# Loading a neighbourhood-attention bias table by DMA, and moving two kinds of elementwise work off GpSimd

## The chip, the cores and the metric

One NeuronCore of a Trainium2 chip runs the whole layer. Its engines are TensorE (PE; PEld is its weight load), VectorE (DVE), ScalarE (ACT), GpSimd (POOL), and SyncE (SP), which here only issues DMA transfers. The metric is device microseconds of one execution. Before the change the median of three runs is 1003.7 us (1003.62 to 1004.75).

## The reference

The input is 1024 tokens of width 1024, all float32. The layer has two halves, and the change touches the first and what hands over to the second:

```
mod = silu(c) @ w_ada + b_ada            -> shift, scale, gate for either half
h   = rmsnorm(x) * (1 + scale_a) + shift_a
q, k, v = h @ w_in                        # two head groups, A and B
A: 8 heads, neighbourhood attention over the 16 x 64 token grid:
   logits = q.k / 8 + rpb[head, dr, dc]   only keys in the 8 x 16 window are seen
B: 8 query heads on 2 key heads, +-128 tokens, rotary positions, a sink logit per head
mix = concat(rmsnorm(A), rmsnorm(B)) @ w_out
x   = x + gate_a * rmsnorm(mix)
h   = rmsnorm(x) * (1 + scale_f) + shift_f
x   = x + gate_f * rmsnorm(MoE(h))        # 4 groups of 8 experts, top 2 in the best group
```

## The kernel before

The kernel writes out every engine's program by hand. All waits are on semaphores, so each engine runs its own list in order, and a wait holds all that stands behind it on that engine or DMA queue.

The stages are: load and normalise x; the q/k/v projections in nine column chunks (n = 0 to 8); attention; the output projection with the residual and the routing logits; the routing tables; the expert loop; the sum at the end. Matrix products of weights are made exact by splitting each float32 operand into a rounded part (`wh`, `woh`, `mh`, type float32r) and the rest (`wl`, `wol`, `ml`), with three products for each pair.

Beside the projections, DVE accumulates the modulation rows into `mods` (line 986). Eight products with ones (`mod_sums`, line 456) sum them over partitions into PSUM, and DVE copies each half row back to `mods` (line 1020, semaphore `mod_ok`). Later POOL multiplies rows 0, 2 and 3 of `mods` by the three learned gains, in six halves (`gained`, line 1380). The gains arrive through one 512-wide buffer, `grow`, so each load on SP (line 320) waits until POOL has used the one before. Row 3 goes into `gfin`, which lies over B's value tile and is written only after B is over.

Attention is 64 steps, `s`. A step is one block of 128 queries for a pair of heads `p`. Steps 0 to 31 are group B (4 pairs x 8 blocks), and steps 32 to 63 are group A (4 pairs x 8 blocks `a`). The blocks of A have six kinds of window (`na_kind`) of 264 to 384 keys. In a step:

- PE forms the logits (`qk`, line 491), two steps ahead of the rest; PE later turns the weights (`turn_weights`, line 500) and multiplies by v (`weigh`, line 516).
- DVE adds bias and mask and takes the row minimum of the negated logits (`scores`, line 1041, PSUM and SBUF in); takes the reciprocal of the row sums (`invert`, line 1048); scales the weights in place in SBUF (`normed`, line 1053, semaphores `norm_a`, `norm_b`); and copies the output (`o_copy`, line 1066). Its order is `scores(s+1,0)`, `invert(s)`, `scores(s+1,1)`, `normed(s,0)`, `normed(s,1)`, `o_copy(s-2)`.
- ACT does exp with the row sum (`weights(s+1)`, line 768) and then copies the turned weights out of PSUM (`turned(s)`, line 778).
- POOL puts the sinks beside the scores of B (`sinks_in`, line 1373); ACT's exp waits for that.

For A, POOL forms the table `biasf` that `scores` adds: for each pair of heads 12 adds (`na_bias_part`, line 1365) of a bias piece from `rpbm` and a mask piece from `nmask`. The 12 of pair 0 stand in POOL's program among the sinks of steps 8 to 19, four of the `gained` at steps 22 to 25. After B follow the last two `gained`, the 12 adds of pair 1, the conversion of W_out's chunks 0 and 1 (`out_weights`: a rounding copy, line 1386, and a subtraction, line 1388), the adds of pairs 2 and 3 (each waits for DVE to be done with that piece of the pair before), and the conversion of chunk 2. Chunk 3 is converted after attention by ACT (line 807) and DVE (line 1096).

SP's list around it: `w_in` chunk 7, the 2 MB table `rpbm`, `w_in` chunk 8, the mask, 16 loads of v into `vwin` (line 329), the six loads of `grow`, W_out chunks 0 and 1 (line 334), the router, W_out chunks 2 and 3 (line 339), and the x tiles of the output projection.

Of the kernel before, what the change touches and what calls it, by code (L numbers as in the profile page):

```python
# [22 lines left out]
P = 128  # L23
# [78 lines left out]

def build(nc, x, consts, vecs, b_rows, g_rows, na_bias, na_mask, sinks, w_mix_ada, w_ada, w_in, w_out, w_router, w_gu, w_down, out):
    BASE = 16512
# [4 lines left out]
    with ExitStack() as ctx:  # L109
        def sem(name):  # L110
            return ctx.enter_context(nc.semaphore(name))
# [30 lines left out]

        rpbm = sbt("rpbm", [P, 8, 512], F32, 10)
        vwin = sbt("vwin", [P, 4, 4, 512], F32, 26)
        ot = sbt("ot", [P, K, S], F32, 58)
        biasf = sbt("biasf", [P, 2 * NA_AT[6]], F32, 90)
        nmask = sbt("nmask", [P, NA_AT[6]], F32, 104.5)
        pb = [[sbt(f"pb{j}{i}", [P, 385], F32, 111.75 + 1.5625 * (3 * j + i)) for i in range(3)] for j in range(2)]
        pt = [[sbt(f"pt{j}{i}", [P, 384], F32, 121.125 + 1.5 * (2 * j + i)) for i in range(2)] for j in range(2)]
        asm = sbt("asm", [P, 32], F32, 9.8125)  # L150
        grow = sbt("grow", [P, 512], F32, 127.25)
        gfin = sbt("gfin", [P, D], F32, 202)
# [65 lines left out]
        adaC_in, mods_zero, brow_in, v_saved = [sem(f"adaC_in{i}") for i in range(2)], sem("mods_zero"), sem("brow_in"), sem("v_saved")  # L218
        vwin_in, rpbm_in, mask_in, grow_in, g_used, bias_ok = (sem(n) for n in ("vwin_in", "rpbm_in", "mask_in", "grow_in", "g_used", "bias_ok"))
        sink_ok, inv_ok, norm_a, norm_b = (sem(n) for n in ("sink_ok", "inv_ok", "norm_a", "norm_b"))  # L220
# [47 lines left out]
        def _(sp):  # L268
# [40 lines left out]
            for n in range(13, N_ADA):  # L309
                next_ada(n)  # L310
            next_win(7)
            sp.wait_ge(v_saved, 16)
            sp.dma_start(rpbm[:, :, :], na_bias).then_inc(rpbm_in, 16)
            next_win(8)

            def next_row(n):

                if n >= 1:
                    sp.wait_ge(g_used, n)
                sp.dma_start(grow[:, :], g_rows[n // 2:n // 2 + 1, 512 * (n % 2):512 * (n % 2) + 512].broadcast_to([P, 512])).then_inc(grow_in, 16)  # L320

            sp.wait_ge(adaC_used, N_ADA)
            sp.wait_ge(proj_mm, 56)
            sp.dma_start(nmask[:, :], na_mask).then_inc(mask_in, 16)
            v_rows = v_dram.rearrange("(r c) d -> r c d", c=GRID_W)
            for ct in range(4):
                cols, first = NA_KEYS[na_kind(ct)][1], na_place(ct)[1]
                for c in range(4):
                    sp.dma_start(vwin[0:4 * cols, ct, c, :], v_rows[4 * c:4 * c + 4, first:first + cols, :]).then_inc(vwin_in, 16)
            for n in range(6):  # L330
                next_row(n)
            sp.wait_ge(qk_mm, STEPS)
            for n in range(2):
                sp.dma_start(wof[n][:, :, :], w_out[n]).then_inc(wout_in[n], 16)
            sp.wait_ge(g_used, 6)
            sp.dma_start(wrt[:, :, :], w_router).then_inc(router_in, 16)
            sp.wait_ge(qk_mm, STEPS + 32)
            for n in range(2, 4):
                sp.dma_start(wof[n][:, :, :], w_out[n]).then_inc(wout_in[n], 16)

            for t in range(T):
                if t == 0:
                    sp.wait_ge(pT_mm, 2 * STEPS)
                    sp.wait_ge(bias_ok, 48)
                if t >= 2:
                    sp.wait_ge(x1_ok, t - 1)
                sp.dma_start(xb[t % 2][:, :], x[P * t:P * t + P, :]).then_inc(xb_in[t % 2], 16)
                if t >= 1:
                    sp.wait_ge(h2_ok, t)
                    sp.dma_start(h2_dram[P * t - P:P * t, :], h2[(t - 1) % 2][:, :]).then_inc(h2_saved[(t - 1) % 2], 16)  # L350
# [320 lines left out]
        def _(act):  # L671
# [109 lines left out]
            for s in range(STEPS):  # L781
                if s + 1 < STEPS:
                    weights(s + 1)
                turned(s)
            load_table(ACT.Sqrt, 0)

# [18 lines left out]
            act.wait_ge(qk_mm, 2 * STEPS)  # L805
            act.wait_ge(wout_hi, 3)
            act.activation(woh[3][:, :, :], wof[3][:, :, :], ACT.Copy).then_inc(wout_hi, 1)
            act.wait_ge(g_used, 6)
            act.wait_ge(o_ok, STEPS)
# [77 lines left out]
        def _(dve):  # L887
# [129 lines left out]
            for p in range(8):  # L1017
                dve.wait_ge(mod_mm, p + 1)
                half = mods[:, p // 2, 512 * (p % 2):512 * (p % 2) + 512]
                dve.tensor_scalar(half, ps[:, 4 + p % 4, :], 1.0 if p // 2 == 2 else 0.0, None, ALU.add).then_inc(mod_ok, 1)  # L1020

# [9 lines left out]
            def scores(s, j):  # L1031
# [6 lines left out]
                if na:  # L1038
                    dve.wait_ge(bias_ok, 12 * p + 2 * na_kind(a) + j + 1)
                least = 3.0e38 if na else nsink[:, 2 * p + j:2 * p + j + 1]  # L1040
# [58 lines left out]
            o_reduce(0, 1)  # L1099
            dve.wait_ge(g_used, 6)  # L1100
            for t in range(T):
# [232 lines left out]
        def _(pool):  # L1334
# [15 lines left out]

            def na_bias_part(p, i):

                kind, j = i // 2, i % 2
                if p == 0 and i == 0:
                    pool.wait_ge(rpbm_in, 16)
                    pool.wait_ge(mask_in, 16)
                if p >= 1:
                    pool.wait_ge(logits_ok, STEPS + 16 * (p - 1) + 2 * NA_LAST[kind] + 2)
                rows, cols = NA_KEYS[kind]
                n = rows * cols  # L1360
                r0, c0 = 4 if kind < 3 else 0, 8 if kind % 3 == 0 else 0
                src = rpbm[:, 2 * p + j, :].rearrange("p (r c) -> p r c", c=32)[:, r0:r0 + rows, c0:c0 + cols]
                three = lambda ap: ap.rearrange("p (r c) -> p r c", c=cols)
                at = 2 * NA_AT[kind] + j * n
                pool.tensor_tensor(three(biasf[:, at:at + n]), src, three(nmask[:, NA_AT[kind]:NA_AT[kind] + n]), ALU.add).then_inc(bias_ok, 1)

            def sinks_in(s):
# [6 lines left out]

            def gained(i):

                cols = slice(512 * (i % 2), 512 * (i % 2) + 512)
                src = mods[:, (0, 2, 3)[i // 2], cols]
                pool.wait_ge(grow_in, 16 * i + 16)
                pool.tensor_tensor(gfin[:, cols] if i >= 4 else src, src, grow[:, :], ALU.mult).then_inc(g_used, 1)  # L1380

            def out_weights(n):

                pool.wait_ge(wout_in[n], 16)
                pool.wait_ge(bias_ok, (24, 24, 48)[n])
                pool.tensor_copy(woh[n][:, :, :], wof[n][:, :, :]).then_inc(wout_hi, 1)
                pool.wait_ge(wout_hi, n + 1)
                pool.tensor_tensor(wol[n][:, :, :], wof[n][:, :, :], woh[n][:, :, :].bitcast(F32), ALU.subtract).then_inc(wout_lo, 1)
# [5 lines left out]
            for s in range(STEPS // 2):  # L1394
                if s + 2 < STEPS // 2:
                    sinks_in(s + 2)
                if 8 <= s < 20:
                    na_bias_part(0, s - 8)
                elif 22 <= s < 26:
                    gained(s - 22)  # L1400
            pool.wait_ge(pv_mm, STEPS // 2)
            gained(4)
            gained(5)
            for i in range(12):
                na_bias_part(1, i)
            out_weights(0)
            out_weights(1)
            for p in (2, 3):
                for i in range(12):
                    na_bias_part(p, i)  # L1410
            out_weights(2)

# [134 lines left out]

def na_masks():

    m = np.zeros((P, NA_AT[6]), np.float32)  # L1550
    for kind, a in enumerate(NA_LAST):
        (r0, c0), (rows, cols) = na_place(a), NA_KEYS[kind]
        row, col = 8 * (a // 4) + np.arange(P) // 16, 16 * (a % 4) + np.arange(P) % 16
        first_row, first_col = np.clip(row - KH // 2, 0, ROWS - KH)[:, None, None], np.clip(col - KW // 2, 0, GRID_W - KW)[:, None, None]
        kr, kc = r0 + np.arange(rows)[None, :, None], c0 + np.arange(cols)[None, None, :]
        seen = (kr >= first_row) & (kr < first_row + KH) & (kc >= first_col) & (kc < first_col + KW)
        m[:, NA_AT[kind]:NA_AT[kind + 1]] = np.where(seen, 0, NEG).reshape(P, rows * cols)
    return m


def na_table(rpb):

    wide = np.zeros((8, 23, 47), np.float32)
    wide[:, 4:4 + 2 * KH - 1, 8:8 + 2 * KW - 1] = rpb
    q = np.arange(P)
    row, col = 7 - q[:, None, None] // 16 + np.arange(16)[None, :, None], 15 - q[:, None, None] % 16 + np.arange(32)[None, None, :]
    return wide[:, row, col].transpose(1, 0, 2, 3).reshape(P, 8 * 512)

# [41 lines left out]
```

## Time and profile before

| | us |
|---|---|
| median of three runs | 1003.7 |
| profiled execution | 1009.47 |
| span of its trace | 1007.4 |
| PE busy | 848.8 (84%) |
| DVE busy | 509.7 (51%) |
| ACT busy | 317.4 (32%) |
| POOL busy | 284.1 (28%) |

The span runs from the first instruction to the last. Busy shares are over the whole span and mix stages with different limits. A row of the timeline gives the start and the length in us, the engine, the line of the code, the operation and its tiles; several neighbours of one line are merged, and "x2" is their number. The bracket at its end is the idle time of the engine before it and what ended that. The granted clock is 1.00 at TensorE's upper level (2.4 GHz) and 0.50 at its lower level (1.2 GHz).

### The profile page before, as it was taken

What the parts mean: (1) busy time and instruction counts of PE and PEld (TensorE: products, weight loads), DVE (VectorE), ACT (ScalarE), POOL (GpSimd) and SP (SyncE); (2) the same over time, 40 slices, a digit from 0 to 9 for tenths busy, and PEclk for the clock granted to TensorE, in tenths of its full rate; (3) what the DMA queues carried; (4) which work ended last, traced back from release to release, by engine and by line L of the source; (5) the groups of instructions that cost most, each with busy time, mean ns of one, the idle gap of its engine ahead of it and who ended that gap; (6) DMA issues with size and microseconds to landing.
All of it is one profiled execution on the core that took longest, in us unless ns stands there. A gap on an engine that the chain in (4) does not pass through costs nothing. (4 is left out here: it accounts for less than half of the span.)

```text
span 1007.4 us, 15052 instructions
## 1 busy us (share of the span) xinstructions
PE 848.8 (84%) x5436; PEld 571.8 (57%) x5436; DVE 509.7 (51%) x1124; ACT 317.4 (32%) x715; POOL 284.1 (28%) x354
## 2 busy tenths in 40 slices
PE   0689999999999897978899944899999989899900
PEld 0679999887756564648899943333333333333300
DVE  4696777331179888985777567111111111112148
ACT  1660012421078784864354320111111111111132
POOL 0140000000014348631110010255555535535221
PEclk9999999999999997998999966899999989999965
DMA  8801347731022120201112193439899999996475
GB/s 354 358 3 42 127 167 256 255 156 42 1 107 90 44 101 2 84 2 42 62 65 85 64 387 142 152 104 346 323 397 424 404 416 391 416 410 205 158 278 236
DMA packets 38580, 193.81 MB, mean 192 GB/s; under 512 B 11777, under 2 KB 11905, under 8 KB 25857
## 3 DMA queue, kind: packets, MB, share of 16 engines
q0 software_dynamic: 22464, 117.48, 29.7%
q1 hardware_dynamic: 16066, 75.67, 19.7%
q8 instruction: 30, 0.49, 0.2%
q14 instruction: 20, 0.16, 0.1%
HBM read 242.39 MB, written 24.12 MB: 265 GB/s over the span
## 5 line engine op out<-in xcount | busy, mean ns | idle before, releaser
L630 PE MATMUL ps<-wgu,xgT 128*64 128x512 f32 x832 | 190.2, 611 | 12.3 <-DMA wgu<-in_w_gu,ixg 10.2
L630 PEld LDWEIGHTS ps<-wgu,xgT 128*64 128x64 f32 x832 | 62.0, 141 | 136.2 <-issue 134.8
L1290 DVE COPY hidT<-ps 128x256 f32<-128x256 f32 x26 | 11.0, 424 | 175.8 <-PE ps L637 175.8
L650 PE MATMUL ps<-wd,hidT 128*64 128x512 f32 x416 | 95.0, 599 | 1.6 <-DVE hidT L1290 1.6
L368 PE MATMUL ps<-wh,hh 128*128 128x256 f32 x320 | 92.2, 288 | 2.2 <-DVE tmk L971 2.2
L369 PE MATMUL ps<-wh,hl 128*128 128x256 f32 x320 | 91.4, 286 | 0.0
L370 PE MATMUL ps<-wl,hh 128*128 128x256 f32 x320 | 91.3, 285 | 0.0
L1373 POOL COPY pb<-nsink 128x1 f32<-128x1 f32 x64 | 10.6, 203 | 248.3 <-PE ps L370 208.7
L1053 DVE TENSOR_SCALAR pb<-pb,asm 128x384 f32<-128x384 f32 (+4 forms) x128 | 80.0, 666 | 0.0
L368 PE MATMUL ps<-woh,mh 128*128 128x256 f32 x256 | 74.9, 293 | 4.2 <-ACT x L819 2.5
L768 ACT ACTIVATE pb<-pb,asm 128x385 f32<-128x385 f32 (+5 forms) x128 | 73.1, 578 | 4.0 <-POOL pb L1373 3.8
L500 PE MATMUL ps<-kt,pb 128*128 128x128 f32 (+1 forms) x368 | 58.4, 293 | 18.2 <-DVE pb L1053 18.1
L369 PE MATMUL ps<-woh,ml 128*128 128x256 f32 x256 | 73.5, 287 | 0.0
L370 PE MATMUL ps<-wol,mh 128*128 128x256 f32 x256 | 73.4, 287 | 0.0
L500 PEld LDWEIGHTS ps<-kt,pb 128*128 128x128 f32 (+1 forms) x368 | 39.5, 140 | 51.9 <-DVE pb L1053 34.6
L778 ACT COPY pt<-ps 128x384 f32<-128x384 f32 (+2 forms) x128 | 54.0, 466 | 44.9 <-PE ps L500 44.6
L857 ACT ACTIVATE sg<-ps 128x256 f32<-128x256 f32 x26 | 10.0, 384 | 177.6 <-PE ps L630 177.6
L368 PEld LDWEIGHTS ps<-wh,hh 128*128 128x128 f32 x320 | 62.2, 194 | 2.4 <-DVE tmk L971 2.4
L370 PEld LDWEIGHTS ps<-wl,hh 128*128 128x128 f32 x320 | 62.2, 195 | 0.0
L369 PEld LDWEIGHTS ps<-wh,hl 128*128 128x128 f32 x320 | 62.2, 194 | 0.0
L986 DVE SCALAR_TENSOR_TENSOR mods<-adaC,small,mods 128x512 f32<-128x512 f32 x64 | 48.0, 750 | 27.5 <-DMA adaC<-in_w_ada 25.6
L1449 POOL DMA_INDIRECT wgu<-in_w_gu,ixg x48 | 48.8, 1017 | 28.5 <-POOL ixg L1440 21.2
(209 smaller groups left out, 1657.6 us busy)
## 6 DMA issues: line engine op xcount, KB each, us to landing
adaC<-in_w_ada SPq DMA_DIRECT2D x16, 1024.0 KB, 6.5
wf<-in_w_in SPq DMA_DIRECT2D x9, 1024.0 KB, 5.0
adaA<-in_w_mix_ada SPq DMA_DIRECT2D x4, 2048.0 KB, 20.6
wgu<-in_w_gu POOLq DMA_DIRECT2D x4, 2048.0 KB, 15.6
yab<-y_dram SPq DMA_DIRECT2D x8, 1024.0 KB, 12.1
xs<-in_x SPq DMA_DIRECT2D x2, 2048.0 KB, 27.0
wof<-in_w_out SPq DMA_DIRECT2D x4, 1024.0 KB, 6.5
xb<-in_x SPq DMA_DIRECT2D x8, 512.0 KB, 4.2
```

The costliest lines, as they stand in the source:

```text
L368: pe.matmul(dst, ah, bh, start=first, stop=False)
L369: pe.matmul(dst, al, bh, start=False, stop=False)
L370: return pe.matmul(dst, ah, bl, start=False, stop=last)
L500: mm = pe.transpose(ps[0:n, 4 + (2 * s + j) % 3, P * i:P * i + P], pb[j][s % 3][:, c:c + n], ident)
L630: mm = pe.matmul(ps[rows, u, :], xgT[u][:, k, rows], wgu[u + 2 * h][:, k, :], start=(k == 0), stop=(k == K - 1))
L650: mm = pe.matmul(ps[rows, 5 + i, :], hidT[u][:, k, rows], wd[u + 2 * h][:, k, 512 * i:512 * i + 512], start=(k == 0), stop=(k == 1))
L768: act.activation(row, row, ACT.Exp, bias=asm[:, at:at + 1], scale=-1.0, accum_out=asm[:, 8 + at:9 + at]).then_inc(exp_ok, 1)
L778: act.copy(pt[j][s % 2][0:n, 0:wide], ps[0:n, 4 + (2 * s + j) % 3, 0:wide]).then_inc(pt_ok, 1)
L986: mark(dve.scalar_tensor_tensor(half, adaC[n % 2][:, k, :], csil[:, at:at + 1], half, ALU.mult, ALU.add))
L1053: dve.tensor_scalar(row, row, asm[:, 16 + at:17 + at], None, ALU.mult).then_inc((norm_a, norm_b)[j], 1)
L1290: dve.tensor_copy(hidT[u][:, :, :].rearrange("p k n -> p (k n)"), ps[:, 4, 0:FF]).then_inc(hidT_ok, 1)
L1449: pool.indirect_dma_start(wgu[u + 2 * h][:, :, :].rearrange("p k n -> p (k n)"), None, gu_rows, bass.IndirectOffsetOnAxis(ap=ixg[v][:, 1 + ...
```

## The change

The bias and the mask of each pair of heads are laid out on the host as one table with 12 pieces (six kinds, two heads), `na_bias` of shape 4 x 128 x 3680, with -1e30 where a key is not seen. SP loads it straight into `biasf` in six transfers per pair; the 48 adds on POOL, `rpbm` and `nmask` go. The gains are loaded as whole rows into two buffers during the projections, and DVE multiplies them in when it copies `mods` out of PSUM; the six products on POOL go. ACT copies row 3 into `gfin` behind step 33. ACT makes the rounded parts of W_out's chunks 0, 1 and 2 behind steps 36, 41 and 54; POOL keeps the subtractions. The router's load moves ahead of W_out's.

```diff
@@ SP
             next_win(7)
+            sp.wait_ge(adaC_used, N_ADA)
+            for n in range(2):
+                sp.dma_start(grow[n][:, :], g_rows[n:n + 1, :].broadcast_to([P, D])).then_inc(grow_in[n], 16)
+            next_win(8)
+            sp.wait_ge(mod_ok, 2)
+            sp.dma_start(grow[0][:, :], g_rows[2:3, :].broadcast_to([P, D])).then_inc(grow_in[0], 16)
+
+            def next_bias(p, kind):
+
+                if p >= 1:
+                    sp.wait_ge(logits_ok, STEPS + 16 * (p - 1) + 2 * NA_LAST[kind] + 2)
+                cols = slice(2 * NA_AT[kind], 2 * NA_AT[kind + 1])
+                sp.dma_start(biasf[:, cols], na_bias[p, :, cols]).then_inc(bias_in[kind], 16)
+
             sp.wait_ge(v_saved, 16)
-            sp.dma_start(rpbm[:, :, :], na_bias).then_inc(rpbm_in, 16)
-            next_win(8)
...
             sp.wait_ge(proj_mm, 56)
-            sp.dma_start(nmask[:, :], na_mask).then_inc(mask_in, 16)
...
-            for n in range(6):
-                next_row(n)
+            for kind in range(6):
+                next_bias(0, kind)
+            sp.wait_ge(mod_ok, 8)
+            sp.dma_start(wrt[:, :, :], w_router).then_inc(router_in, 16)
             sp.wait_ge(qk_mm, STEPS)
             for n in range(2):
                 sp.dma_start(wof[n][:, :, :], w_out[n]).then_inc(wout_in[n], 16)
-            sp.wait_ge(g_used, 6)
-            sp.dma_start(wrt[:, :, :], w_router).then_inc(router_in, 16)
-            sp.wait_ge(qk_mm, STEPS + 32)
-            for n in range(2, 4):
-                sp.dma_start(wof[n][:, :, :], w_out[n]).then_inc(wout_in[n], 16)
+            for p in range(1, 4):
+                for kind in range(6):
+                    next_bias(p, kind)
+                if p == 2:
+                    for n in range(2, 4):
+                        sp.dma_start(wof[n][:, :, :], w_out[n]).then_inc(wout_in[n], 16)
@@ ACT, attention
                 turned(s)
+                if s == STEPS // 2 + 1:
+                    act.wait_ge(pv_mm, STEPS // 2)
+                    act.wait_ge(mod_ok, 8)
+                    act.copy(gfin[:, :], mods[:, 3, :]).then_inc(gfin_ok, 1)
+                if s in (36, 41, 54):
+                    n = (36, 41, 54).index(s)
+                    act.wait_ge(wout_in[n], 16)
+                    act.activation(woh[n][:, :, :], wof[n][:, :, :], ACT.Copy).then_inc(wout_hi, 1)
@@ DVE
-                dve.tensor_scalar(half, ps[:, 4 + p % 4, :], 1.0 if p // 2 == 2 else 0.0, None, ALU.add).then_inc(mod_ok, 1)
+                if p // 2 == 1:
+                    dve.tensor_copy(half, ps[:, 4 + p % 4, :]).then_inc(mod_ok, 1)
+                    continue
+                dve.wait_ge(grow_in[p // 2 == 2], 32 if p // 2 == 3 else 16)
+                gain = grow[p // 2 == 2][:, 512 * (p % 2):512 * (p % 2) + 512]
+                dve.scalar_tensor_tensor(half, ps[:, 4 + p % 4, :], 1.0 if p // 2 == 2 else 0.0, gain, ALU.add, ALU.mult).then_inc(mod_ok, 1)
...
-                    dve.wait_ge(bias_ok, 12 * p + 2 * na_kind(a) + j + 1)
+                    dve.wait_ge(bias_in[na_kind(a)], 16 * p + 16)
@@ POOL
             def out_weights(n):
 
-                pool.wait_ge(wout_in[n], 16)
-                pool.wait_ge(bias_ok, (24, 24, 48)[n])
-                pool.tensor_copy(woh[n][:, :, :], wof[n][:, :, :]).then_inc(wout_hi, 1)
                 pool.wait_ge(wout_hi, n + 1)
                 pool.tensor_tensor(wol[n][:, :, :], wof[n][:, :, :], woh[n][:, :, :].bitcast(F32), ALU.subtract).then_inc(wout_lo, 1)
...
-                if 8 <= s < 20:
-                    na_bias_part(0, s - 8)
-                elif 22 <= s < 26:
-                    gained(s - 22)
-            pool.wait_ge(pv_mm, STEPS // 2)
-            gained(4)
-            gained(5)
-            for i in range(12):
-                na_bias_part(1, i)
-            out_weights(0)
-            out_weights(1)
-            for p in (2, 3):
-                for i in range(12):
-                    na_bias_part(p, i)
-            out_weights(2)
+            for n in range(3):
+                out_weights(n)
```

## Rows read from the trace of the kernel before

**Rows 1.** Window of group A: us, PE, PEld, DVE, ACT, POOL busy, clock, DMA, GB/s.

```profile
357.50:454.00 96.50, 82.38 (x697) 52.70 (x695) 85.22 (x256) 63.45 (x193) 57.31 (x46) 0.91 0.14 49
```

**Rows 2.** Waits, 282 to 455 us: total us, times, longest us.

```profile
PEld ps L500 <- DVE pb L1053: 34.6, 35, 4.3
```

**Rows 3.** Groups by line on POOL, 281 to 455 us: busy, mean ns, idle before.

```profile
L1365 POOL TENSOR_TENSOR biasf<-rpbm,nmask 128x264 f32<-128x264 f32 (+3 forms) x48 | 41.8, 890 | 13.2 <-DVE asm L1041 13.2
```

**Rows 4.** Timeline, third conversion of W_out, and DVE's pair in a quiet step.

```profile
427.65 1.89 POOL L1386 CAST woh<-wof 128x2048 fp32r<-128x2048 f32 x1
429.62 4.49 POOL L1388 TENSOR_TENSOR wol<-wof,woh 128x2048 fp32r<-128x2048 f32 x1
...
427.75 6.53 DVE L1053 TENSOR_SCALAR pb<-pb,asm 128x288 f32<-128x288 f32 x2
...
448.49 0.74 DVE L1053 TENSOR_SCALAR pb<-pb,asm 128x384 f32<-128x384 f32 x2
```

**Rows 5.** Timeline of DVE, reciprocals: steps 15, 23, 31, 34, 39, 42, 44, 54, 55, 58, 62, 63.

```profile
317.75 0.16 DVE L1048 RECIPROCAL asm<-asm 128x2 f32<-128x2 f32 x1
...
336.08 0.16 DVE L1048 RECIPROCAL asm<-asm 128x2 f32<-128x2 f32 x1
...
357.58 0.16 DVE L1048 RECIPROCAL asm<-asm 128x2 f32<-128x2 f32 x1
...
364.31 0.17 DVE L1048 RECIPROCAL asm<-asm 128x2 f32<-128x2 f32 x1
...
376.85 0.15 DVE L1048 RECIPROCAL asm<-asm 128x2 f32<-128x2 f32 x1
...
393.60 0.15 DVE L1048 RECIPROCAL asm<-asm 128x2 f32<-128x2 f32 x1
...
401.34 0.16 DVE L1048 RECIPROCAL asm<-asm 128x2 f32<-128x2 f32 x1
...
425.14 0.15 DVE L1048 RECIPROCAL asm<-asm 128x2 f32<-128x2 f32 x1
...
427.33 0.15 DVE L1048 RECIPROCAL asm<-asm 128x2 f32<-128x2 f32 x1
...
440.62 0.16 DVE L1048 RECIPROCAL asm<-asm 128x2 f32<-128x2 f32 x1
...
450.13 0.16 DVE L1048 RECIPROCAL asm<-asm 128x2 f32<-128x2 f32 x1
...
454.04 0.15 DVE L1048 RECIPROCAL asm<-asm 128x2 f32<-128x2 f32 x1
```

**Rows 6.** Timeline of ACT, end of group B, an exp and the wait before it.

```profile
350.15 0.62 ACT L768 ACTIVATE pb<-pb,asm 128x385 f32<-128x385 f32 x1 [2.55 <-POOL pb L1373]
```

**Rows 7.** Timeline of a quiet step: PE's turn of step 61, ACT's exp of 62.

```profile
449.65 0.88 PE L500 MATMUL ps<-kt,pb 128*128 128x128 f32 x6
...
448.68 0.62 ACT L768 ACTIVATE pb<-pb,asm 128x384 f32<-128x384 f32 x1
```

**Rows 8.** Groups by line on ACT, 281 to 463 us, columns as in rows 3.

```profile
L807 ACT ACTIVATE woh<-wof 128x2048 fp32r<-128x2048 f32 x1 | 1.9, 1894 | 0.0
L768 ACT ACT_TABLE_LOAD x1 | 1.3, 1283 | 0.0
```

**Rows 9.** Timeline, projections: end of the modulation sums, last weight load, a row's copy.

```profile
204.79 3.11 DVE L986 SCALAR_TENSOR_TENSOR mods<-adaC,small,mods 128x512 f32<-128x512 f32 x4 [0.21 <-DVE mods L986]
...
230.22 0.33 SPq L289 DMA_DIRECT2D wf<-in_w_in  x1
...
275.51 0.69 DVE L1020 TENSOR_SCALAR mods<-ps 128x512 f32<-128x512 f32 x1 [5.66 <-PE ps L456]
```

**Rows 10.** DMA issues by line: KB each, median us to landing.

```profile
wof<-in_w_out SPq DMA_DIRECT2D x4, 1024.0 KB, 6.5
nmask<-in_na_mask SPq DMA_DIRECT2D x1, 920.0 KB, 4.4
```

**Rows 11.** Window of 2 us behind the first two conversions, columns as in rows 1.

```profile
396.00:398.00 2.00, 2.00 (x10) 1.10 (x7) 1.14 (x7) 0.30 (x1) 1.98 (x4) 0.50 0.00 0
```

More of the change, by code:

```diff
@@ L100, in sw_window, with build @@
     return lo, hi - lo + 1, lo - b + 1
-def build(nc, x, consts, vecs, b_rows, g_rows, na_bias, na_mask, sinks, w_mix_ada, w_ada, w_in, w_out, w_router, w_gu, w_down, out):
+def build(nc, x, consts, vecs, b_rows, g_rows, na_bias, sinks, w_mix_ada, w_ada, w_in, w_out, w_router, w_gu, w_down, out):
     BASE = 16512
@@ L141, in build @@
         kfar = sbt("kfar", [P, 2, S], F32, 130)
-        rpbm = sbt("rpbm", [P, 8, 512], F32, 10)
         vwin = sbt("vwin", [P, 4, 4, 512], F32, 26)
@@ L146, in build @@
         biasf = sbt("biasf", [P, 2 * NA_AT[6]], F32, 90)
-        nmask = sbt("nmask", [P, NA_AT[6]], F32, 104.5)
         pb = [[sbt(f"pb{j}{i}", [P, 385], F32, 111.75 + 1.5625 * (3 * j + i)) for i in range(3)] for j in range(2)]
@@ L150, in build @@
         asm = sbt("asm", [P, 32], F32, 9.8125)
-        grow = sbt("grow", [P, 512], F32, 127.25)
+        grow = [sbt(f"grow{i}", [P, D], F32, 122 + 4 * i) for i in range(2)]
         gfin = sbt("gfin", [P, D], F32, 202)
@@ L218, in build @@
         adaC_in, mods_zero, brow_in, v_saved = [sem(f"adaC_in{i}") for i in range(2)], sem("mods_zero"), sem("brow_in"), sem("v_saved")
-        vwin_in, rpbm_in, mask_in, grow_in, g_used, bias_ok = (sem(n) for n in ("vwin_in", "rpbm_in", "mask_in", "grow_in", "g_used", "bias_ok"))
+        vwin_in, gfin_ok, grow_in, bias_in = sem("vwin_in"), sem("gfin_ok"), [sem(f"grow_in{i}") for i in range(2)], [sem(f"bias_in{i}") for i in range(6)]
         sink_ok, inv_ok, norm_a, norm_b = (sem(n) for n in ("sink_ok", "inv_ok", "norm_a", "norm_b"))
@@ L311, in _ @@
             next_win(7)
-            sp.wait_ge(v_saved, 16)
-            sp.dma_start(rpbm[:, :, :], na_bias).then_inc(rpbm_in, 16)
-            next_win(8)
[L316 to L322, printed above, removed]
+            sp.wait_ge(adaC_used, N_ADA)
[9 more added lines that the diff above has]
+                sp.dma_start(biasf[:, cols], na_bias[p, :, cols]).then_inc(bias_in[kind], 16)
+            sp.wait_ge(v_saved, 16)
             sp.wait_ge(proj_mm, 56)
-            sp.dma_start(nmask[:, :], na_mask).then_inc(mask_in, 16)
             v_rows = v_dram.rearrange("(r c) d -> r c d", c=GRID_W)
@@ L343, in _ @@
                     sp.wait_ge(pT_mm, 2 * STEPS)
-                    sp.wait_ge(bias_ok, 48)
                 if t >= 2:
@@ L805, in _ @@
             act.wait_ge(qk_mm, 2 * STEPS)
-            act.wait_ge(wout_hi, 3)
             act.activation(woh[3][:, :, :], wof[3][:, :, :], ACT.Copy).then_inc(wout_hi, 1)
-            act.wait_ge(g_used, 6)
+            act.wait_ge(gfin_ok, 1)
             act.wait_ge(o_ok, STEPS)
@@ L1099, in _ @@
             o_reduce(0, 1)
-            dve.wait_ge(g_used, 6)
+            dve.wait_ge(gfin_ok, 1)
             for t in range(T):
@@ L1349, in _ @@
             pool.memset(mods[:, :, :], 0.0).then_inc(mods_zero, 1)
[L1351 to L1365, printed above, removed]
             def sinks_in(s):
@@ L1373, in sinks_in @@
                     pool.tensor_copy(pb[j][s % 3][:, keys(s):keys(s) + 1], nsink[:, 2 * p + j:2 * p + j + 1]).then_inc(sink_ok, 1)
[L1375 to L1380, printed above, removed]
             def out_weights(n):
-                pool.wait_ge(wout_in[n], 16)
-                pool.wait_ge(bias_ok, (24, 24, 48)[n])
-                pool.tensor_copy(woh[n][:, :, :], wof[n][:, :, :]).then_inc(wout_hi, 1)
                 pool.wait_ge(wout_hi, n + 1)
@@ L1545, in constants, with na_table @@
     return c
-def na_masks():
-    m = np.zeros((P, NA_AT[6]), np.float32)
+def na_table(rpb):
+    wide = np.zeros((8, 23, 47), np.float32)
+    wide[:, 4:4 + 2 * KH - 1, 8:8 + 2 * KW - 1] = rpb
+    table = np.zeros((4, P, 2 * NA_AT[6]), np.float32)
     for kind, a in enumerate(NA_LAST):
@@ L1553, in na_masks @@
         row, col = 8 * (a // 4) + np.arange(P) // 16, 16 * (a % 4) + np.arange(P) % 16
-        first_row, first_col = np.clip(row - KH // 2, 0, ROWS - KH)[:, None, None], np.clip(col - KW // 2, 0, GRID_W - KW)[:, None, None]
+        row, col = row[:, None, None], col[:, None, None]
+        first_row, first_col = np.clip(row - KH // 2, 0, ROWS - KH), np.clip(col - KW // 2, 0, GRID_W - KW)
         kr, kc = r0 + np.arange(rows)[None, :, None], c0 + np.arange(cols)[None, None, :]
         seen = (kr >= first_row) & (kr < first_row + KH) & (kc >= first_col) & (kc < first_col + KW)
[L1557 to L1567, printed above, removed]
+        laid = np.where(seen, wide[:, kr - row + 11, kc - col + 23], np.float32(NEG)).reshape(4, 2, P, rows * cols)
+        table[:, :, 2 * NA_AT[kind]:2 * NA_AT[kind + 1]] = laid.transpose(0, 2, 1, 3).reshape(4, P, 2 * rows * cols)
+    return table
 def kernel(**a):
@@ L1591 @@
         "g_rows": np.stack([a["g_post_mix"][0], a["g_pre_ffn"][0], a["g_post_ffn"][0]]),
-        "na_bias": na_table(a["na_rpb"][0]).reshape(P, 8, 512),
-        "na_mask": na_masks(),
+        "na_bias": na_table(a["na_rpb"][0]),
         "sinks": a["swa_sinks"],
```

## The prediction

> **What bounds the kernel now.** The chain of waits that ended last covers only the final sum, so it says nothing about attention, and I read by stage. First the windows: in group A PE is busy 82 of 96.5 us, DVE 85 and POOL 57, and the granted clock falls to a mean of 0.91 [rows 1]. Next the waits: PE's weight load stands 34.6 us behind DVE's scaling of the weights, up to 4.3 us at a time [rows 2]. Then the timeline around the longest of them. DVE's pair of multiplications takes 0.74 us in a quiet step and 6.53 us from 427.75, when POOL rounds a chunk of W_out (1.89) and subtracts it (4.49). The pair ends as POOL ends, at 434.1 [rows 4]. So a long POOL instruction holds this DVE instruction, `normed`, and PE, ACT and all later steps stand behind it.
>
> How much that costs comes from the reciprocals, one per step [rows 5]. Group A takes 454.04 - 357.58 = 96.46 us for 32 steps. Quiet steps of each kind, put together, give the floor: blocks 0 to 2 take 364.31 - 357.58 = 6.73, blocks 3 to 6 take 450.13 - 440.62 = 9.51, block 7 takes 427.33 - 425.14 = 2.19. That is 18.43 for eight steps, 2.30 a step and 73.7 for the group; 22.7 us are lost. Where:
>
> - Conversions of chunks 0 and 1: 401.34 - 376.85 = 24.49 for blocks 0 to 4. Quiet they take 6.73 + 2 x 9.51/4 = 11.49. Lost: 13.0.
> - Conversion of chunk 2: 440.62 - 427.33 = 13.29 against 6.73. Lost: 6.6.
> - The last step, where POOL's first products for the output projection stand: 454.04 - 450.13 = 3.91 against 2.19. Lost: 1.7.
> - The rest, 22.7 - 13.0 - 6.6 - 1.7 = 1.4, is what POOL's adds cost, although they are 41.8 us of POOL work in 48 pieces [rows 3]. A piece of 0.89 us mostly fits between two pairs of multiplications.
>
> So three conversions lose 19.6 us for 3 x 6.38 = 19.1 us on POOL: about what POOL is occupied.
>
> **The change part by part.**
>
> *The adds on POOL go.* In group A this gives back the 1.4. In group B it gives nothing by itself: steps 16 to 23, half of them with an add, take 336.08 - 317.75 = 18.33 us, 2.29 a step, as quiet ones do.
>
> *The products with the gains go from POOL.* They are late in group B: POOL waits there for the next load of a gain, its sinks come late, and ACT waits for them, once 2.55 us [rows 6]. Steps 24 to 31 take 357.58 - 336.08 = 21.50 against 18.33. That gives back 3.2. What is late next is the plain cycle of PE and DVE.
>
> *The gains on DVE.* Six copies of 0.69 us get one more operand from SBUF; four accumulations of the same width take 3.11 us, 0.78 each. DVE idles 5.66 us before such a copy, while PE works on a projection [rows 9]. Cost 0; if that cover were gone, 6 x 0.09 = 0.5. The two new loads on SP, and the wait for the last modulation sum (207.9), stand ahead of W_in's last chunk, but that load waits for PE until 230.22 anyway [rows 9]. A load of 920 KB landed in 4.4 us [rows 10], so the two gains of 512 KB each are there long before PE is done with the chunk before. Cost 0.
>
> *The table by DMA.* 24 loads of 264 to 384 KB; by the mask's 4.4 us for 920 KB [rows 10] they land within 4 or 5 us. Pair 0's stand behind the loads of v, and both have all of group B, whose steps 15 to 31 alone take 40 us [rows 5]. A later pair's piece is loaded when the pair before has used it, seven or eight steps (16 us) ahead of its use. Hidden by these steps; if all six pieces of a pair landed one step late each, 2.3 us each. I take 0.
>
> *The roundings on ACT.* ACT needs 1.89 us for a chunk [rows 8], the same as POOL, and ACT is busy 63.5 of 96.5 us in group A [rows 1]. Take a quiet step [rows 7]. If the rounding stood where the exp of step 62 begins, it would run from 448.68 to 450.57, with the exps (two of 0.62 and their sums, 1.4) to 452.0, and DVE would reach its pair at about 452.5. POOL's subtraction would run from 450.57 to 455.06 and hold the pair. PE could turn the first head's weights at 455.06 + 0.37 = 455.4, instead of one quiet step after 449.65, at 451.95. That is 3.5 us late, and a refill of the pipeline on top. From the other side, 6.6 lost for 6.38 on POOL [rows 4, 5] makes 4.49 x 1.03 = 4.6. I take 4.5, nearer to the second, which has refill and clock in it: 3 x 4.5 = 13.5, against 19.6. This gives back 6.1. Bounds: nothing lost at all (0), and roundings and subtractions losing what they lose now (6.5 each). So the stall doesn't go; it is cut by the rounding's share.
>
> That an ACTIVATE with Copy stands between exps isn't in the trace of before; between the nearest rows, it needs no table load or two of 1.28 us [rows 8] each time. I take none, since line 778 copies twice in every step between exps and line 768 has one load in all; the other end is 6 x 1.28 = 7.7 us. The Trainium skill's page "ScalarE: Activation LUTs", section "Table sets: the hidden batching unit", tells to batch functions by their table set, which speaks against this edit, and also says that cheap ones such as copy stand in every set. By the first alone the gain would shrink by that 7.7, by the second not at all; the trace has no such instruction between exps.
>
> *ACT's copy of row 3 into `gfin`*, half a chunk, about 1 us, once. ACT and DVE have that much slack together in a quiet step; cost 0, at most 1. W_out's transfers take 6.5 us [rows 10]: chunks 0 and 1 are issued as PE forms step 31's logits, five steps ahead of ACT's wait, and chunk 2 six steps ahead.
>
> **Sum.** 1.4 + 3.2 + 6.1 = 10.7 us less. The profiled execution took 1009.47 (span 1007.4) and would take 998.8. It was 5.8 longer than the median of the runs, which has the same attention; taking 10.7 off the median gives 993.0. What follows attention, the expert loop with its transfers too, is started by it and moves up whole.
>
> **The rivals.**
>
> 1. *The subtraction alone holds DVE as little as the adds do*, because DVE mostly slips in. For: 48 adds cost only 1.4. Against: 4.49 us is two steps, and no pair can be outside it. All of 19.6 would come back: 1.4 + 3.2 + 19.6 = 24.2, 979.5. Half of it: 14.4, 989.
> 2. *A conversion still loses what it loses now*, 6.5, since ACT's rounding delays the exps before the subtraction holds the pair. Against: DVE's pair of the step before is already done when ACT rounds. The gain is 1.4 + 3.2 = 4.6: 999.1.
> 3. *Table loads around the roundings*: 10.7 - 7.7 = 3.0, 1000.7.
> 4. *Slower: a conversion becomes a chain on ACT and POOL and leaves PE at its lower clock.* ACT's 1.89 and POOL's 4.49 would run one after the other with both DVE and PE out of work, and PE would then work at the lower level (0.50 [rows 11]) for two steps, as between 393.60 and 401.34: 7.74 us against 4.76, 3.0 more. That is 9.4 a conversion, 28.2 in all, 8.6 more than now; less 4.6, 4.0 slower: 1007.7. It decides from 19.6 + 4.6 = 24.2, that is 8.1 a conversion. For: after the first two conversions this happened. Against: it followed two stalls in a row; now five steps lie between.
> 5. *The change doesn't do what it says*: the tables land late and DVE waits for them. Against: the 16 us above. At one step late for 18 pieces, 41 us slower. Hardly likely.
>
> **How the numbers follow.** Forecast (3.5 to 5.3 a conversion; 990 to 996): 0.57. Rival 1, in whole or half: 0.14. Rival 2: 0.15. Rival 3: 0.04. Rival 4: 0.06. Rival 5: 0.02. Something else near no change: 0.02. The range from 984 to 1000.8 takes in the forecast, rivals 2 and 3 and the half of rival 1, and leaves out some 0.16. A change of 0.2% (2 us) is about what a measurement of this kernel can tell. Faster, below 1001.7: 0.57 + 0.14 + 0.15 + 0.02 of rival 3 = 0.88. Within 0.2%: the other half of rival 3, the near cases and a part of rival 4, 0.06. Slower: 0.06.
>
> **What would show it.** Right: reciprocals of quiet steps still 2.30 us apart; steps 24 to 31 at 18.3; POOL with three instructions of 4.5 us in group A, and at each one a pair on line 1053 of about 3 us and a loss of 4 to 5 us; group A at some 89 us; no table load between exps; no wait of DVE's scores for a DMA. Wrong: stalls of 6 us or of under 2, a clock at 0.50 for long after each, or a stage after attention that doesn't move up.

## The result

The changed kernel takes 1001.67 us (median of 13 runs, 997.09 to 1008.29), the kernel before 1009.36 us (13 runs, 1002.74 to 1012.29). The ratio is 0.9936, with a 95% interval of 0.9914 to 0.9959: 0.4 to 0.9% faster. The profiled execution went from 1009.47 to 1002.07 us, its span from 1007.4 to 1000.2.

Where the 7.2 us of the span come from is read off DVE's reciprocals, one per step, as in [rows 5]. Group B (step 0 to 31) went from 73.6 to 69.9 us, group A (31 to 63) from 96.5 to 92.0. So attention gave 8.1 us. The stretch up to the first reciprocal took 1.5 us more, the one behind the last 0.6 less. The gains' loads and copies stand in the first; but the kernels below that start like the changed one reach that reciprocal at 282.8 to 286.0 us, the kernel before at 284.0, so no cost of theirs can be told from this.

The timeline of DVE in the changed kernel, reciprocals of steps 23, 31 and 63, answers to [rows 5]; group A is 447.40 - 355.44 = 91.96, steps 24 to 31 are 18.31:

```profile
337.13 0.16 DVE L1063 RECIPROCAL asm<-asm 128x2 f32<-128x2 f32 x1
...
355.44 0.16 DVE L1063 RECIPROCAL asm<-asm 128x2 f32<-128x2 f32 x1
...
447.40 0.15 DVE L1063 RECIPROCAL asm<-asm 128x2 f32<-128x2 f32 x1
```

The changed kernel's waits from 282 to 448 us (total, times, longest), against [rows 2]. PE still stands behind DVE's multiplications, 20.6 us instead of 34.6, and nearly as long at a time:

```profile
PEld ps L503 <- DVE pb L1068: 20.6, 15, 3.9
```

Groups of POOL from 281 to 448 us and of ACT from 281 to 451 us, columns as in [rows 3]. The 48 adds are gone and the three subtractions are left. ACT's three roundings are there; the one table load at line 771 is the first exp's:

```profile
L1377 POOL TENSOR_TENSOR wol<-wof,woh 128x2048 fp32r<-128x2048 f32 x3 | 13.5, 4514 | 63.2 <-ACT woh L795 63.2
...
L795 ACT ACTIVATE woh<-wof 128x2048 fp32r<-128x2048 f32 x3 | 5.8, 1922 | 0.0
L771 ACT ACT_TABLE_LOAD x1 | 1.3, 1283 | 0.0
```

The timeline of all engines around the first conversion, to be read beside [rows 4]:

```profile
370.12 1.92 ACT L795 ACTIVATE woh<-wof 128x2048 fp32r<-128x2048 f32 x1
...
372.11 4.51 POOL L1377 TENSOR_TENSOR wol<-wof,woh 128x2048 fp32r<-128x2048 f32 x1 [20.39 <-ACT woh L795]
...
373.26 0.17 DVE L1063 RECIPROCAL asm<-asm 128x2 f32<-128x2 f32 x1 [1.60 <-ACT pb L771]
373.79 3.38 DVE L1068 TENSOR_SCALAR pb<-pb,asm 128x384 f32<-128x384 f32 x2
...
376.90 1.54 PE L503 MATMUL ps<-kt,pb 128*128 128x128 f32 x6 [3.49 <-DVE pb L1068]
```

First the exps come late by ACT's rounding, and DVE waits 1.60 us for them. Then POOL's subtraction holds the pair of multiplications, 3.38 us instead of 0.74. PE waits 3.49 us, and its next turn takes 1.54 us where 0.88 is usual. The windows behind it and behind the third conversion (columns as in [rows 1]) say why; the granted clock is at or near its lower level. By windows of 1 us it stays there for some 3 us behind the first two conversions and some 7 behind the third:

```profile
378.00:380.00 2.00, 2.00 (x17) 1.34 (x17) 0.73 (x5) 1.79 (x6) 0.00 (x0) 0.55 0.33 83
...
432.00:434.00 2.00, 2.00 (x10) 1.24 (x8) 1.12 (x7) 0.24 (x1) 0.00 (x0) 0.50 0.00 0
```

The transfers of the table mostly land as costed [rows 10], in a median of 2.9 to 4.1 us by size, the slowest in 15.0, and no instruction waits for one:

```profile
biasf<-in_na_bias SPq DMA_DIRECT2D x8, 264.0 KB, 4.1
```

### The profile page after: what moved, and what is told of

It reads as the page before. It is cut to its first block and busy times, and to the rows that moved or that the text cites. A ratio compares the mean times of both kernels' runs of the same rounds, so it can differ in the third digit from the quotient of the medians.

```text
span 1000.2 us, 15019 instructions
## 1 busy us (share of the span) xinstructions
PE 846.2 (85%) x5436; PEld 572.5 (57%) x5436; DVE 488.3 (49%) x1124; ACT 323.4 (32%) x719; POOL 229.4 (23%) x297
## 5 line engine op out<-in xcount | busy, mean ns | idle before, releaser
L653 PEld LDWEIGHTS ps<-wd,hidT 128*64 128x64 f32 x416 | 27.5, 136 | 50.7 <-issue 48.4
L1310 DVE TENSOR_SCALAR yg<-ps,tabs 128x512 f32<-128x512 f32 x26 | 19.5, 751 | 73.6 <-PE ps L653 73.6
```

The lines of the kernel that those rows point to most:

```text
L653: mm = pe.matmul(ps[rows, 5 + i, :], hidT[u][:, k, rows], wd[u + 2 * h][:, k, 512 * i:512 * i + 512], start=(k == 0), stop=(k == 1))
L1310: dve.tensor_scalar(yg[u][:, 512:D], ps[:, 6, :], tabs[:, ds(b, 1), 3:4].bitcast(F32).rearrange("p a c -> p (a c)"), None, ALU.mult).then_ ...
```

## The experiments

Theory 1, from the timeline: what counts is how long the one POOL instruction is that holds DVE's pair, and the clock that PE loses while it waits. The rivals were that POOL's work costs DVE its whole length however it is cut, that ACT's rounding is the main loss, and that the pipeline's refill and not the clock makes the steps behind a hold long. This table collects all kernels. "Group B" and "group A" are the distances of the reciprocals as above, in one profiled execution each; the ratio is to the kernel before, run beside it.

| kernel | group B | group A | ratio, 95% interval |
|---|---|---|---|
| before | 73.6 | 96.5 | 1 |
| e3: gains on DVE alone | 70.4 | 94.5 | 0.9959 [0.9935, 0.9983] |
| e5: e3 and the table by DMA | 69.9 | 93.0 | 0.9926 [0.9899, 0.9953] |
| e2: changed, roundings on POOL | 69.9 | 94.0 | 0.9938 [0.9919, 0.9956] |
| changed | 69.9 | 92.0 | 0.9936 [0.9914, 0.9959] |
| e8: changed, roundings in 4 pieces | 69.9 | 89.2 | 0.9867 [0.9832, 0.9903] |
| e7: changed, PE kept busy | 69.9 | 87.3 | 0.9862 [0.9829, 0.9895] |
| e9: e2, PE kept busy | 69.9 | 86.5 | 0.9845 [0.9809, 0.9882] |
| e1: changed, subtractions in 8 pieces | 69.9 | 82.1 | 0.9804 [0.9774, 0.9834] |
| e4: e1 and roundings in 4 pieces | 69.9 | 77.2 | 0.9762 [0.9733, 0.9792] |
| e10: e2, both in 8 pieces on POOL | 69.9 | 76.6 | 0.9763 [0.9731, 0.9796] |
| e6: e4 and products in 4 pieces | 69.9 | 75.3 | 0.9746 [0.9715, 0.9777] |
| e11: e10 and products in 4 pieces | 69.9 | 74.7 | 0.9715 [0.9672, 0.9758] |

**e1, the subtraction in pieces.**

```diff
-                pool.tensor_tensor(wol[n][:, :, :], wof[n][:, :, :], woh[n][:, :, :].bitcast(F32), ALU.subtract).then_inc(wout_lo, 1)
+                for k in range(K):
+                    last = pool.tensor_tensor(wol[n][:, k, :], wof[n][:, k, :], woh[n][:, k, :].bitcast(F32), ALU.subtract)
+                last.then_inc(wout_lo, 1)
```

> The changed kernel with each of POOL's three subtractions cut into 8 pieces of 256 columns; the work is the same. In the changed kernel group A takes 92.0 us (reciprocal of step 31 to that of step 63), where quiet steps and the last step's 1.7 would give 75.4, so a conversion loses about 5.3. Theory 1 (DVE's multiplication waits for the end of the one POOL instruction that runs, not for POOL's work): the hold shrinks to about 0.6 us a multiplication, the clock stays at 1.00, only the late exps behind ACT's rounding (about 1.5 us) remain, group A falls to 80 to 83 us, and the time falls by some 10 us against the changed kernel. Rival (POOL's work slows DVE for as long as it lasts, however it is cut): group A stays at 91 to 93. Rival (ACT's rounding is most of a conversion's loss): 88 to 90.

Group A fell to 82.1 us, as theory 1 said. In the timeline of e1 POOL works longer than before (5.89 us for the eight pieces), and yet DVE's pair takes 1.44 us, where it took 3.38 in the changed kernel:

```profile
372.60 5.89 POOL L1378 TENSOR_TENSOR wol<-wof,woh 128x256 fp32r<-128x256 f32 x8 [20.39 <-ACT woh L795]
374.27 1.44 DVE L1068 TENSOR_SCALAR pb<-pb,asm 128x384 f32<-128x384 f32 x2
```

POOL's work didn't shrink, its longest instruction did; the rival of the whole work falls. One part of the expectation missed: the clock was to stay at 1.00, and behind the first conversion it was at 0.50 for some 3 us (376 to 380). The Trainium skill's page "SBUF — State Buffer", section "Who interferes with whom", has a rule for this: a VectorE instruction in a 2-port mode and a GpSimd instruction contend for a shared port pair, and whichever issues first has it for its whole instruction. The traces agree as far as they go: in the changed kernel the pair that starts inside the subtraction ends 0.55 us behind its end (377.17 and 376.62), and with eight pieces of 0.74 us it takes 1.44. No row shows the mode of the multiplication.

**e2, the roundings back on POOL.**

```diff
-                if s in (36, 41, 54):
-                    n = (36, 41, 54).index(s)
-                    act.wait_ge(wout_in[n], 16)
-                    act.activation(woh[n][:, :, :], wof[n][:, :, :], ACT.Copy).then_inc(wout_hi, 1)
...
+                pool.wait_ge(wout_in[n], 16)
+                pool.wait_ge(pt_ok, 2 * (36, 41, 54)[n] + 2)
+                pool.tensor_copy(woh[n][:, :, :], wof[n][:, :, :]).then_inc(wout_hi, 1)
                 pool.wait_ge(wout_hi, n + 1)
```

> The changed kernel with the three roundings back on POOL, ahead of their subtractions and at the same steps (36, 41, 54). Theory 1: the hold is then the rounding and the subtraction, 6.4 us, a conversion loses 6.5 to 7, group A takes 95 to 97 us, and the move of the roundings to ACT is worth 3 to 4.5 us in all. Rival (ACT's late exps cost what POOL's rounding cost, so the move is worth nothing): group A at 91.5 to 92.5.

Group A took 94.0 us: the move of the roundings was worth 2.0 us, between the two theories, and in time nothing that can be told (0.9938 beside 0.9936). The timeline of e2 shows why the rounding cost so little on POOL:

```profile
367.66 2.05 POOL L1375 CAST woh<-wof 128x2048 fp32r<-128x2048 f32 x1 [18.64 <-ACT pt L781]
369.79 4.51 POOL L1377 TENSOR_TENSOR wol<-wof,woh 128x2048 fp32r<-128x2048 f32 x1
...
369.30 5.21 DVE L1065 TENSOR_SCALAR pb<-pb,asm 128x384 f32<-128x384 f32 x2
```

It begins as one pair ends and is over at 369.71, 0.4 us into the next. Pairs start some 2.3 us apart, so a POOL instruction of 2 us falls almost whole between two of them, and only the subtraction holds. My expectation had taken the hold for rounding plus subtraction, which was wrong.

**e3, the gains alone.** The kernel before, with the change's edits of `grow`, of `mods` and of `gfin`:

```diff
-                elif 22 <= s < 26:
-                    gained(s - 22)
...
-            gained(4)
-            gained(5)
...
+                dve.scalar_tensor_tensor(half, ps[:, 4 + p % 4, :], 1.0 if p // 2 == 2 else 0.0, gain, ALU.add, ALU.mult).then_inc(mod_ok, 1)
```

> The kernel before with the gains alone moved to DVE and the copy of row 3 to ACT; adds and conversions stay on POOL. Theory: group B from the first to the last reciprocal falls from 73.6 to about 70 us, steps 24 to 31 from 21.5 to 18.3; group A stays within 1 us of 96.5; the time falls by about 3.5 us. Rival (the 12 adds in group B cost something too): group B falls only to 71 to 72.

Group B fell by 3.2 us, and steps 24 to 31 to 18.3, as expected. Group A was to stay within 1 us and fell by 2.0. With the two products gone from its start, POOL begins the conversions earlier, and PE's clock came back sooner. In the kernel before it is at the lower level for 13.6 us without a break. In e3, by windows of 1 us, it is there for some 7 us, at 1.00 from 388 to 391, and at 0.50 again for some 3. These are the window of the kernel before, at its first two conversions and behind them, and one of e3, in which the clock comes back:

```profile
386.50:400.10 13.60, 11.28 (x61) 7.32 (x63) 11.65 (x26) 5.58 (x17) 12.88 (x10) 0.50 0.00 0
```

```profile
386.00:388.00 2.00, 1.80 (x7) 0.44 (x5) 2.00 (x1) 0.16 (x1) 2.00 (x1) 0.60 0.00 0
```

That the clock makes the 2.0 us is argued from these windows; no run tries it alone.

**e5, the table as well.** e3 with the change's `next_bias` on SP, and without `na_bias_part`:

```diff
-                if 8 <= s < 20:
-                    na_bias_part(0, s - 8)
...
-            for i in range(12):
-                na_bias_part(1, i)
-            out_weights(0)
-            out_weights(1)
-            for p in (2, 3):
-                for i in range(12):
-                    na_bias_part(p, i)
-            out_weights(2)
+            for n in range(3):
+                out_weights(n)
```

> The kernel of e3 (gains on DVE) with the table loaded by DMA as in the changed kernel, so that POOL's adds are gone and all three conversions stay on POOL, the first two back to back. Theory (the adds cost 1 to 2 us in group A and nothing in group B): group A falls from e3's 94.5 us to 92.5 to 93.5, group B from 70.4 to 69.9. Rival (the adds cost more because they also stand in DVE's way behind the conversions): group A at 91 or less. Rival (the loads into the table come late): DVE's scores wait for a DMA and group A grows.

Group A fell by 1.4 us to 93.0 and group B by 0.4 to 69.9. The 36 adds that stand in group A are 31.7 us of POOL's work (the other 12 of the 48 stand in group B), so adds cost little. The 1.4 is not their price alone: the conversions stand at other steps in e5 (from 35 and 50) than in e3 (from 40 and 57). Of the adds alone, the steps 35 to 38, beside which POOL adds for the second pair of heads, take 10.31 us in e3 and 9.39 in e2, which has none: 0.9. e5 is the changed kernel with the roundings on POOL, the first two conversions back to back and the router's load behind W_out's, and its time can't be told from the changed kernel's.

**e7, PE kept busy.** 16 matmuls into columns that nobody reads, where PE waits behind a subtraction:

```diff
+                if s in (38, 43, 56):
+                    pe.wait_ge(pt_ok, 2 * s - 2)
+                    for _ in range(16):
+                        pe.matmul(ps[:, 4 + 2 * s % 3, 3 * P:4 * P], ident, ident, start=True, stop=True)
                 for j in range(2):
```

> The changed kernel with 16 idle matmuls of 128 columns (some 2.4 us at the upper level) on PE ahead of the turn of steps 38, 43 and 56, where it waits 3.5 us behind a subtraction; they write columns of PSUM that nobody reads. Theory: the steps behind a subtraction (40, 45 and 58 at 3.55, 3.80 and 3.79 us instead of 2.2 to 2.4) are long because PE works at its lower level there; with PE busy in the hold the clock stays at 1.00, these steps fall to 2.2 to 2.6, and group A from 92.0 to 87 to 88.5 us. Rival (they are long because the pipeline of exp, turn and product has to fill again): group A at 91 to 93.

Group A fell by 4.7 us to 87.3. The two steps of the first hold are unchanged (3.88 and 4.40 us, in the changed kernel 3.88 and 4.38), and the steps behind the holds fell as expected: 40 from 3.55 to 2.25, 45 from 3.80 to 2.53, 58 from 3.79 to 2.29. The timeline of e7 and its window behind the first conversion:

```profile
373.02 3.84 PE L501 MATMUL ps<-kt 128*128 128x128 f32 x32
...
376.70 0.82 PE L507 MATMUL ps<-kt,pb 128*128 128x128 f32 x6
```

```profile
378.00:380.00 2.00, 2.00 (x20) 1.16 (x17) 1.51 (x7) 1.47 (x7) 0.00 (x0) 1.00 0.48 129
```

The 16 matmuls take 3.84 us, where I had estimated 2.4. The turn takes 0.82 us again, and the clock is 1.00 where it was 0.55. So the clock, not the refill, made those steps long, at 4.7/3 = 1.6 us a conversion. What is left of a conversion is (87.3 - 76.6)/3 = 3.6 us, with e10 as the kernel in which conversions cost almost nothing.

**e9, both.** e2 with 13 such matmuls between the turns of the two heads of the same steps:

```diff
                     mm.then_inc(pT_mm, 1)
+                    if j == 0 and s in (38, 43, 56):
+                        pe.wait_ge(pt_ok, 2 * s - 1)
+                        for _ in range(13):
+                            pe.matmul(ps[:, 4 + (2 * s + 1) % 3, 3 * P:4 * P], ident, ident, start=True, stop=True)
```

> The kernel of e2 (roundings on POOL at the same steps) with 13 idle matmuls on PE between the turns of the two heads of steps 38, 43 and 56, where PE waits 3 to 3.4 us behind the subtraction. Theory (what a conversion costs beside the clock is the hold of one pair of multiplications; POOL's rounding runs mostly between two pairs, so its move to ACT gave back little, and ACT's late exps took as much): with the clock kept up group A falls from e2's 94.0 to 86.5 to 88.5 us, within 1 us of e7's 87.25. Rival (POOL's rounding holds DVE for its 1.9 us and the move is worth that, hidden by the clock's luck): group A at 90 to 93.

Group A fell to 86.5, 0.8 below e7. With the clock kept up in both, the roundings on ACT are no gain at all; the 2.0 us between e2 and the changed kernel were the clock's, which behind the third conversion was at 0.50 for some 10 us in e2 and some 7 in the changed kernel.

**e8, roundings in pieces, subtractions whole.**

```diff
-                if s in (36, 41, 54):
...
+                for n, first in enumerate((36, 41, 54)):
+                    if first <= s < first + 4:
+                        if s == first:
+                            act.wait_ge(wout_in[n], 16)
+                        of = slice(2 * (s - first), 2 * (s - first) + 2)
+                        last = act.activation(woh[n][:, of, :], wof[n][:, of, :], ACT.Copy)
+                        if s == first + 3:
+                            last.then_inc(wout_hi, 1)
```

> The changed kernel with ACT's roundings in 4 pieces behind four steps, as in e4, and POOL's subtractions whole. Theory (late exps and the hold add up, 1.5 us a conversion for the exps): group A falls from 92.0 to 86.5 to 88.5 us. Rival (the late exps lie inside the hold and cost nothing of their own): group A stays at 90.5 to 92.5.

89.2 us lies between the two. Late exps cost about 0.9 us a conversion of their own here, (92.0 - 89.2)/3. In e1, without a long hold, they cost 1.1 and 1.3 at the second and third conversion, step for step against e10, and 3.1 at the first, where the clock fell too. That the rest of it lies inside the hold in e8 is argued.

**e4, both in pieces.** The edits of e1 and e8 together.

> The changed kernel with the subtractions in 8 pieces as in e1 and ACT's roundings in 4 pieces of 512 columns behind four steps in a row (36 to 39, 41 to 44, 54 to 57). Theory 1, with ACT's slack of some 0.6 us a step: the late exps go as well, group A takes 76 to 79 us, 3 to 5 less than e1, and the time falls by some 14 us against the changed kernel. Rival (ACT has no slack, so pieces cost as much as a whole rounding, 1.5 us a chunk): group A as in e1 within 1 us.

Group A 77.2 us, 4.9 less than e1: ACT's slack takes in a piece of 0.64 us a step. The rival falls.

**e10, both in pieces on POOL.** e2 with `for k in range(K)` around the rounding and around the subtraction, as in e1.

> The kernel of e2 with both the rounding and the subtraction on POOL cut into 8 pieces of 256 columns; nothing of W_out's conversion on ACT. Theory (only the length of one POOL instruction counts): group A falls from 94.0 us to 76.5 to 79.5, as near to the floor as e4 with its pieces on ACT (77.2), and the time as in e4 within 3 us. Rival (16 pieces in a row, some 9 us, make DVE wait at each pair for several steps): group A at 81 to 84.

Group A 76.6 us. The timeline of e10: sixteen pieces, 9 us in all, over four steps, and pairs of 0.96 and 1.11 us:

```profile
369.59 3.20 POOL L1376 CAST woh<-wof 128x256 fp32r<-128x256 f32 x8 [18.64 <-ACT pt L781]
371.23 0.96 DVE L1065 TENSOR_SCALAR pb<-pb,asm 128x384 f32<-128x384 f32 x2
372.87 5.82 POOL L1380 TENSOR_TENSOR wol<-wof,woh 128x256 fp32r<-128x256 f32 x8
373.44 1.11 DVE L1065 TENSOR_SCALAR pb<-pb,asm 128x288 f32<-128x288 f32 x2
```

So the roundings needn't have left POOL; only the instructions had to be short.

**e6 and e11, the last step.** e4 and e10 with POOL's products ahead of the output projection cut as well:

```diff
-                pool.tensor_tensor(ob[t % 2][:, :, :], ot[:, :, P * t:P * t + P], bc(vt[:, V_BETA:V_BETA + K].unsqueeze(2), 2, P), ALU.mult).then_inc(ob_ok, 1)
+                for k in range(0, K, 2):
+                    last = pool.tensor_tensor(ob[t % 2][:, k:k + 2, :], ot[:, k:k + 2, P * t:P * t + P], bc(vt[:, V_BETA + k:V_BETA + k + 2].unsqueeze(2), 2, P), ALU.mult)
+                last.then_inc(ob_ok, 1)
```

> The kernel of e4 with POOL's products ahead of the output projection (1.9 us each) cut into 4 pieces. Theory 1: the last step of group A falls from 3.9 to 2.4 to 2.8 us, group A from 77.2 to about 76 us, and the time by 1 to 2 us. Rival (the pieces take longer on POOL and the first product of the output projection waits for them): group A falls as said, and the time doesn't.

> The kernel of e10 (roundings and subtractions on POOL in 8 pieces) with POOL's products ahead of the output projection in 4 pieces, as in e6. Theory: group A falls from 76.6 to 74.5 to 75 us, within 1.5 us of the quiet floor of 73.7, and the ratio to the kernel before is 0.973 to 0.976. Rival (the products' pieces delay the first product of the output projection): the ratio stays at e10's 0.976 or above although group A falls.

The last step fell from 3.91 to 2.03 and 2.04 us, more than the 2.4 to 2.8 expected, and group A to 75.3 and 74.7. The ratios fell by 1.6 and 4.8 parts in a thousand against e4 and e10, but their intervals overlap, and of e11's some 4.8 us group A explains only 1.9. e11 takes 979.88 us beside 1009.7 of the kernel before, 2.85% less, and is the fastest kernel here. The window of its group A shows what bounds it now: PE is busy 75.86 of 76 us, at the upper level:

```profile
353.00:429.00 76.00, 75.86 (x712) 50.10 (x712) 63.93 (x259) 64.12 (x196) 30.14 (x54) 1.00 0.40 128
```

## Why the prediction was right or wrong

The direction was right, and so was what holds DVE: one long POOL instruction. Two steps failed, the level that the gain was taken from and the price put on the roundings. The gain was 6.5 us by the ratio (0.64% of 1009.4) and 8.1 in the two traces' attention, not 10.7, and the measured 1001.67 lies outside the stated range of 984 to 1000.8.

- **The level.** I took 10.7 off 1003.7, the median of three runs. The 13 runs now on record lie from 1002.74 to 1012.29 with a median of 1009.36: 5.7 us of the miss of 8.7, the larger part. The profiled execution, at 1009.47, had been the better base. I had seen the 5.8 us between the two and let them go without a term in the range. What makes runs of one kernel differ by 10 us stays open.
- **Gains, group B:** 3.2 forecast, 3.2 in e3, 3.6 in the changed kernel. Right, and the way was as told: steps 24 to 31 at 18.3. In group A, where I had given them nothing, e3 shows 2.0 more.
- **Gains on DVE during the projections:** cost 0. The copies take 0.69 us with the second operand too, and the start of the kernel shows no loss beyond its spread.
- **Adds:** 1.4 forecast for group A, 1.4 from e3 to e5. That the two agree is partly luck. The forecast was what a floor of 73.7 left over; against the steps of e11, whose group A takes 74.7, about 1.1 is left, and the difference between e3 and e5 has the conversions' other places in it. In group B the adds cost 0.4 (70.4 to 69.9 us), where I had taken nothing; 12 of the 48 stand there, so the 41.8 us of work were not all group A's.
- **The table by DMA:** no wait of DVE's scores, as forecast.
- **Table loads:** none beside the roundings; ACT has one load for 128 exps and three roundings, so rival 3 falls. The Trainium skill's page "ScalarE: Activation LUTs", section "Table sets: the hidden batching unit", says that cheap functions such as copy stand in every set; the trace agrees with its one load.
- **Roundings on ACT:** 6.1 forecast. This is the term of the sum that failed. It gave 1.1 us in group A (e5 to the changed kernel) or 2.0 (e2 to it), nothing that the times can tell, and minus 0.8 with the clock kept up (e9 to e7). Three parts of it:
  - The conversion afterwards, 4.5 forecast, is (92.0 - 76.6)/3 = 5.1. The hand-made sum along the quiet step gave 3.5, and e7, with the clock kept up, shows 3.6. I had added 1.0 for refill and clock; e7 shows 1.6, by the clock alone.
  - The conversion before, 6.5, was not a conversion's own price. Three on POOL without adds lose (93.0 - 76.6)/3 = 5.5. Behind the first two PE's lower clock lasted 13.6 us in the kernel before and some 10 in e5, where they also stand back to back; that this makes the difference is argued.
  - The proportion "what POOL is occupied is lost" was read from two places, at one of which the rounding happened to begin just as a pair did [rows 4]. A rounding of 2 us mostly falls between two pairs (e2), as most adds of 0.89 us do.
- **The quiet floor** of 73.7 us was a little low; e11 reaches 74.7, with PE busy all the time. I had put it together from blocks 0 to 2 of the first pair of heads, and later pairs take some 0.3 us more there (18.36 us for eight steps of the first pair in e11, 18.78 for a later one without pieces).
- **Rivals.** 2, that a conversion still loses what it loses now because the rounding delays the exps, gave a gain of 4.6 us. That is nearer than 10.7 to the 6.5 of the ratio, but not to the traces' 8.1. Its mechanism is seen: DVE waits 1.60 us for the exps before the hold. Its size is too large, 5.1 a conversion and not 6.5. 1 and 5 didn't happen. Of rival 4 the fall of the clock behind each conversion is real, but its price was 1.6 us and not 3.0. It had also been named as a sign of being wrong, and came for some 3, 3 and 7 us.

## What to carry to other kernels

In this kernel a GpSimd instruction that held up a VectorE instruction on the path cost by its length, not by its share of the engine's work: 36 adds of 0.9 us cost at most 1.4 us in group A, three conversions with subtractions of 4.5 us cost 15, late exps and lower clock among them. Cut it until a piece fits between two of VectorE's before moving it elsewhere; the move to ScalarE bought nothing that could be told in the time, cutting both instructions 1.7%. And when a stall of TensorE is priced, look whether the granted clock falls behind it and add the longer steps there (1.6 us for each wait of 3.5 here), and take the level of the forecast from as many executions as there are, the profiled one among them.

## What the runs showed that I had not expected

Useless matmuls made the kernel faster: 16 of them in each of three holds, 3.84 us of PE's time where it waited 3.5, took 4.7 us off group A, because the granted clock stayed at 1.00 where it had fallen to 0.50. And a longer POOL total (5.89 us in pieces for 4.51 whole) made attention 9.8 us shorter.
